# Latent attention: one head's keys for two 512-token chunks made by two neighbouring matmuls into the lower and upper half of one PSUM bank

## The diff under test

Two chunks share one task and one bank. Two matmuls with the same 64 weight columns write partitions 0 to 63 and 64 to 127 of the bank; ScalarE reads them out with two copies, VectorE with two subtractions, each of 64 x 512 as before. A semaphore of its own (`upper_hi`) tells VectorE that the first copy is done. A head has two `k` tasks in place of four: one in its tick 0 and one in tick 1, where two stood in each.

```diff
-            return [[("q", h), ("k", h, 0), ("k", h, 1)], [("r", h), ("k", h, 2), ("k", h, 3)],
+            return [[("q", h), ("k", h, 0)], [("r", h), ("k", h, 1)],
                     vs[0:2] + mx[0:1], vs[2:4] + mx[1:2], mx[2:4], mx[4:6], mx[6:8], [("row", h)]]
...
+        HALVES = ((0, slice(0, NOPE)), (1, slice(NOPE, P)))
+        def key_columns(i, part):
+            first = (2 * i + part) * 512
+            return slice(first, first + 512)
...
 ScalarE, keys(task)
-                    act.activation(k[h % 2][0][0:NOPE, i * 512:(i + 1) * 512], J[n % 2][0:NOPE, :], ACT.Copy)\
-                        .then_inc(j_act, 1)
+                    for part, r in HALVES:
+                        act.activation(k[h % 2][0][0:NOPE, key_columns(i, part)], J[n % 2][r, :], ACT.Copy)\
+                            .then_inc(j_act if part else upper_hi, 1)
...
 VectorE, keys(task)
-                    dve.wait_ge(j_act, n + 1)
-                    dve.tensor_tensor(k[h % 2][1][0:NOPE, at], J[n % 2][0:NOPE, :],
-                                      k[h % 2][0][0:NOPE, at].bitcast(F32), ALU.subtract).then_inc(j_dve, 1)
+                    dve.wait_ge(upper_hi, h * 2 + i + 1)
+                    for part, r in HALVES:
+                        at = key_columns(i, part)
+                        if part:
+                            dve.wait_ge(j_act, n + 1)
+                        last = dve.tensor_tensor(k[h % 2][1][0:NOPE, at], J[n % 2][r, :],
+                                                 k[h % 2][0][0:NOPE, at].bitcast(F32), ALU.subtract)
+                    last.then_inc(j_dve, 1)
...
 TensorE, keys(task)
-                    pe.matmul(J[n % 2][0:NOPE, :], wk[:, h * NOPE:(h + 1) * NOPE], ckvT[:, i * 512:(i + 1) * 512],
-                              start=True, stop=True).then_inc(j_ready, 1)
+                    for part, r in HALVES:
+                        last = pe.matmul(J[n % 2][r, :], wk[:, h * NOPE:(h + 1) * NOPE], ckvT[:, key_columns(i, part)],
+                                         start=True, stop=True)
+                    last.then_inc(j_ready, 1)
```

More of the change, by code:

```diff
@@ L1155, in stage_latent_attn @@
         j_ready, j_act, j_dve = m.sem("j_ready"), m.sem("j_act"), m.sem("j_dve")
+        upper_hi = m.sem("upper_hi")
         q_t, q_rot, qpe_hi, qpe_lo = (m.sem(n) for n in ("q_t", "q_rot", "qpe_hi", "qpe_lo"))
@@ L1545, in keys @@
                     _, h, i = task
-                    n, at = J_AT[task], slice(i * 512, (i + 1) * 512)
-                    dve.wait_ge(j_act, n + 1)
-                    dve.tensor_tensor(k[h % 2][1][0:NOPE, at], J[n % 2][0:NOPE, :],
-                                      k[h % 2][0][0:NOPE, at].bitcast(F32), ALU.subtract).then_inc(j_dve, 1)
+                    n = J_AT[task]
+                    dve.wait_ge(upper_hi, h * 2 + i + 1)
[6 more added lines that the diff above has]
+                    last.then_inc(j_dve, 1)
                 def values(task):
@@ L1752, in maximum @@
                     pe.wait_ge(qpe_hi, h + 1)
-                    pe.wait_ge(j_act, J_AT["k", h, (hi - 1) // 512] + 1)
+                    pe.wait_ge(j_act, J_AT["k", h, (hi - 1) // 1024] + 1)
                     if h < 2:
@@ L1789, in scores @@
                         pe.wait_ge(a_out, A_AT["row", h] + 1)
-                        pe.wait_ge(j_dve, J_AT["k", h, NK - 1] + 1)
+                        pe.wait_ge(j_dve, J_AT["k", h, NK // 2 - 1] + 1)
                         pe.wait_ge(qpe_lo, h + 1)
```

## The computation

```python
B_HEADS, B_NOPE, B_ROPE, B_VDIM, KV_LORA, SEQ = 8, 64, 32, 64, 128, 2048

def _mla_prompt(q_nope, q_pe, c_kv, k_pe, w_uk, w_uv):
    k_nope = jnp.einsum('bsc,chd->bshd', c_kv, w_uk)      # the keys of the change
    v = jnp.einsum('bsc,chd->bshd', c_kv, w_uv)
    ...
    def one(args):
        qn, qp, i = args
        s = (jnp.einsum('bqhd,bkhd->bhqk', qn, k_nope)
             + jnp.einsum('bqhr,bkr->bhqk', qp, k_pe)).astype(jnp.float32) * MLA_SCALE
        s = jnp.where(kpos[None, :] <= qpos[:, None], s, -jnp.inf)
        p = jax.nn.softmax(s, axis=-1).astype(v.dtype)
        return jnp.einsum('bhqk,bkhd->bqhd', p, v)
```

## Where the time went without the edit

| | before |
|---|---|
| time, median of 3 runs | 830.45 us (828.36 to 833.66) |
| span of the profiled execution (core 6, the slowest) | 827.1 us |
| spans of the 8 cores in it | 818.6 to 827.1 us |
| TensorE matmul busy, whole span | 728.6 us (88%) |
| VectorE, ScalarE, GpSimd busy | 50%, 42%, 21% |
| key matmuls (L1694), 64 records for 32 chunks | 35.4 us busy |

### Its profile

One profiled execution on the slowest core, in us unless ns is written; L12 is line 12 of the kernel. 1 busy time (PEld: TensorE's weight loads), 2 busy tenths in 40 slices (PEclk: granted clock), 3 DMA queues, 4 the chain that ended last, 5 costly groups with the idle time before them and its releaser, 6 DMA issues. The chain is left out here.

```text
span 827.1 us, 13175 instructions; the slowest of 8 cores (818.6 to 827.1 us)
## 1 busy us (share of the span) xinstructions
PE 728.6 (88%) x4876; PEld 641.7 (78%) x4876; DVE 414.1 (50%) x918; ACT 347.5 (42%) x765; POOL 175.9 (21%) x195
## 2 busy tenths in 40 slices
PE   1799999989999999899999479987998999686896
PEld 1699999879999998899999246756776789555783
DVE  2675564322333235454555365788665753424443
ACT  3665664433322324434433316543554554203422
POOL 0011111210010101211111433244363453101340
PEclk9999999999999999999999869988999998798899
DMA  8655544485837634885441340111242110076711
GB/s 209 179 153 155 154 132 106 116 221 101 163 81 155 132 82 118 177 192 137 107 114 22 92 137 27 25 27 26 53 150 55 52 26 1 6 180 178 229 53 53
DMA packets 70775, 90.46 MB, mean 109 GB/s; under 512 B 9754, under 2 KB 55698, under 8 KB 70406
## 3 DMA queue, kind: packets, MB, share of 16 engines
q1 hardware_dynamic: 63624, 57.11, 27.0%
q0 software_dynamic: 6000, 30.80, 15.5%
q10 hardware_dynamic: 1088, 1.70, 0.8%
HBM read 84.31 MB, written 16.30 MB: 122 GB/s over the span
## 5 line engine op out<-in xcount | busy, mean ns | idle before, releaser
L107 PE MATMUL dil_J<-early_xT_hi,dil_w_hi 128*128 128x260 f32 (+5 forms) x480 | 160.8, 335 | 3.5 <-DVE dil_w_lo L892 3.5
L108 PE MATMUL dil_J<-early_xT_lo,dil_w_hi 128*128 128x260 f32 (+5 forms) x480 | 150.2, 313 | 0.0
L109 PE MATMUL dil_J<-early_xT_hi,dil_w_lo 128*128 128x260 f32 (+5 forms) x480 | 150.0, 313 | 0.0
L107 PEld LDWEIGHTS dil_J<-early_xT_hi,dil_w_hi 128*128 128x128 f32 x480 | 91.2, 190 | 7.4 <-DVE dil_w_lo L892 3.7
L108 PEld LDWEIGHTS dil_J<-early_xT_lo,dil_w_hi 128*128 128x128 f32 x480 | 91.1, 190 | 3.5
L109 PEld LDWEIGHTS dil_J<-early_xT_hi,dil_w_lo 128*128 128x128 f32 x480 | 91.0, 190 | 1.9
L1347 POOL TENSOR_TENSOR mla_p_lo<-mla_p,mla_p_hi 128x512 fp32r<-128x512 f32 (+1 forms) x64 | 69.9, 1101 | 103.1 <-ACT mla_p_hi L1444 102.9
L107 PE MATMUL front_gp<-early_xT_hi,front_w_hi 128*128 128x260 f32 x192 | 56.0, 292 | 2.2 <-ACT all_gates L353 2.2
L438 DVE TENSOR_TENSOR front_w_lo<-early_raw,front_w_hi 128x1024 fp32r<-128x1024 f32 x24 | 29.3, 1224 | 50.7 <-ACT front_w_hi L346 50.7
L108 PE MATMUL front_gp<-early_xT_lo,front_w_hi 128*128 128x260 f32 x192 | 54.6, 284 | 0.0
L109 PE MATMUL front_gp<-early_xT_hi,front_w_lo 128*128 128x260 f32 x192 | 54.1, 282 | 0.0
(11 more groups left out here) (303 smaller groups left out, 1931.5 us busy)
## 6 DMA issues: line engine op xcount, KB each, us to landing
early_raw<-in_w_in POOLq DMA_DIRECT2D x26, 512.0 KB, 4.7
dil_raw<-in_w_in SPq DMA_DIRECT2D x18, 512.0 KB, 5.7
front_xin<-in_x SPq DMA_DIRECT2D x16, 512.0 KB, 4.7
early_raw<-in_w_in SPq DMA_DIRECT2D x16, 512.0 KB, 5.8
out_oraw<-in_w_out SPq DMA_DIRECT2D x8, 512.0 KB, 4.3
out_win_sample<-in_state_win POOLq DMA_DIRECT2D x2, 1984.0 KB, 15.6
mla_window<-scr_hs SPq DMA_DIRECT2D x12, 256.0 KB
mla_window<-in_state_win SPq DMA_DIRECT2D x9, 256.0 KB
```

Source lines behind the costliest of these rows:

```text
L107: pe.matmul(out, w[0], x[0], start=first, stop=False)
L108: pe.matmul(out, w[0], x[1], start=False, stop=False)
L109: return pe.matmul(out, w[1], x[0], start=False, stop=last)
```

## Measured

Change in run time: -0.79%.

| | before | after |
|---|---|---|
| time, median (lowest to highest) | 830.45 us (828.36 to 833.66), 5 runs | 823.97 us (822.73 to 825.11), 4 runs |
| ratio, 95% interval | | 0.9921, 0.9895 to 0.9946 |
| span of the profiled execution, slowest core | 827.1 us | 822.1 us |
| spans of the 8 cores in it | 818.6 to 827.1 us | 809.3 to 822.1 us |
| mean granted TensorE clock, by core | 0.950 to 0.959 | 0.918 to 0.946 |

Runs in which the cores of one die had a lower clock than the others (among them one of the kernel after, 856.85 us, and three of four in the experiment that moves VectorE's division) are left out of every comparison.

A forecast was written before the change was run, and what follows sets the result against it. TensorE was taken to set the pace, running scores, values and side tasks in one order. The terms summed to a gain of 5 us without overlap, 10 to 14 with, middle 9 us: 821 us, range 811 to 831.

The forecast's parts named there:

- A wait of about 1.1 us a head vanishes: In tick 0, the second key chunk's wait for the queries' read-out goes: about 1.1 us in seven heads, 7.7 us.
- The matmuls of a pair may overlap: Key matmuls in different column halves overlap: 0.46 to 0.93 us in 16 pairs, 7 to 15 us; chance one in two.
- Perhaps a third of the gain is waited out: In later ticks the maxima wait for VectorE, busy 19.40 of 25 us; perhaps a third of the gain is waited out.
- The forecast of 9 us less: Whole kernel: the middle of 5 us gained without overlap and 10 to 14 us with it, giving 821 us.
- The price forecast for the other side: ScalarE's copies ahead of the exponentials, both readers in one bank: scores and maxima slip 0.6 us in 16 pairs; 835 us.

## Review

### Why the time fell, and why by 6.5 us where TensorE saved 21

The main cause: with the two chunks of a pair next to each other, the wait for the queries' bank between them is gone (1.1 us a head) and the two matmuls run at the same time in two column halves (1.00 us a pair in place of 1.86). TensorE saves about 21.3 us by that, an estimate at full clock; some 5.8 us arrive at the end of the stage (244.4 to 238.6 us, mean of the cores) and 6.5 in the kernel's time (830.45 to 823.97 us, ratio 0.9921, 0.9895 to 0.9946). The rest is waited out within a few microseconds, or lost because TensorE, which now stands still more in some heads, runs longer at half clock.

Heads are counted from 0. A head is 8 ticks of work, and its ticks also make the next head's queries and keys and, in every second head, values; these pass through two PSUM banks in turn.

Point by point, as the prediction had it:

- *A wait of about 1.1 us a head vanishes, 7.7 us in all.* Right at full clock, high in sum. With the pair in one bank but its matmuls kept from overlapping, heads at full clock became 1.1 and 0.8 us shorter. Over the whole kernel that alone was worth 0.4% (ratio 0.9964), about 3 of the 7.7 us. Where a head starts at half clock the first chunk runs on into the wait: TensorE stood idle for it 4.9 us in all before, mean of the cores.
- *The matmuls of a pair may overlap, one chance in two, 0.46 to 0.93 us a pair.* They overlap nearly in full: 0.86 us a pair, 1.00 against 1.86 us, in one bank and in two (1.01). The Trainium skill's page TensorEngine Tiling (Array Packing) (Tiling Modes, Key Properties) states that tiles operate independently and that different tiles can execute matmuls in parallel. The trace agrees.
- *Perhaps a third of the gain is waited out where the maxima wait for VectorE; 10 to 14 us remain with overlap.* This step failed. A third for the waits was about right in size, but not at the maxima, and a second loss, to the clock, was put at nothing: it took about 9 us.
- *The forecast of 9 us less, 6.5 measured.* The nearness is partly luck. The 9 us are a middle between 5 without overlap and 10 to 14 with it (two thirds of the stated terms give 15 at the upper end). With the overlap that was found, 0.86 us a pair, the same sum gives 14 us, over twice what came.

How the loss divides can be read from TensorE's time between the first scores and the last product with the values, mean of the 8 cores in one execution each. The last column is an estimate: 0.86 us less for each pair that overlaps, plus half of the change in time at half clock (and 4.6 us for the fillers, which are told below).

| us, against the kernel before | idle | working | working, estimated |
|---|---|---|---|
| the change | -0.5 | -2.7 | -12.0 + 10.3 = -1.7 |
| the change, its pairs kept from overlapping | -3.3 | +1.3 | +2.1 |
| kernel before, overlap alone, in tick 1 | +2.7 | -2.8 | -6.0 + 2.4 = -3.6 |
| the change, fillers in a wait of every second head | -2.1 | -3.9 | -12.0 + 4.6 + 3.4 = -4.0 |
| the change, VectorE's division moved later | -1.7 | -7.6 | -12.0 + 4.8 = -7.2 |
| the change, second buffer for the sample windows | -0.5 | -2.4 | -12.0 + 10.9 = -1.1 |
| kernel before, second buffer for the sample windows | +1.0 | +3.5 | +4.4 |

The two terms give the working time within 1.3 us in all seven rows. So of the 19.7 us that the 7 heads should have saved (7.7 of wait, 12.0 of overlap) 3.2 arrived, about 7 do not show as less idle time, and about 9 went into half clock.

The first loss is the next wait. TensorE's idle time hardly changed, 19.7 to 19.2 us: the 4.9 us for the queries' bank went, but waits for the keys' read-out by VectorE rose from nothing to 2.7 us and those for GpSimd from 0.7 to 1.6. The wait that the prediction named, for the maxima, stayed at 9.2 and 9.3 us. In heads with full clock 1.9 us of 2.8 arrived (25.6 to 23.7 us). With the overlap alone, in tick 1 only, nothing arrived (ratio 1.0009): the value matmuls, which come next, waited 0.69 us for VectorE to read the keys out of their bank. The same wait stands in the kernel after (timeline of its core 7, head 3):

```profile
584.33 1.08 PE L1708 MATMUL mla_J<-all_ckvT,all_wk 128*64 128x512 f32 x4
...
586.78 1.11 PE L1720 MATMUL mla_J<-late_wv,all_ckvT 128*128 128x128 f32 x8
588.58 1.13 PE L1720 MATMUL mla_J<-late_wv,all_ckvT 128*128 128x128 f32 x8 [0.69 <-DVE mla_k_lo L1560]
```

The second is the clock, which the prediction did not have. In the heads TensorE's time at half clock went from 19.3 to 39.8 us, mean of the cores: 9.3 us more in head 4, 9.6 more in heads 0 to 2. Head 4 shows it best: it has no values to make, so TensorE soon stands ahead of its helpers. The timeline of core 7 after, all engines:

```profile
611.64 0.99 POOL L1366 DMA_INDIRECT late_pages<-in_cache_kpe,mla_table  x1 [0.27 <-issue]
612.63 5.01 POOL L1354 TENSOR_TENSOR mla_p_lo<-mla_p,mla_p_hi 128x512 fp32r<-128x512 f32 x4
614.08 0.36 PE L1838 MATMUL mla_O<-mla_p_hi,mla_v_hi 128*128 128x256 f32 x1 [0.93 <-POOL mla_p_lo L1354]
...
616.11 1.82 DVE L1599 TENSOR_TENSOR all_gates<-mla_u,mla_inv 64x256 f32<-64x256 f32 x1
...
617.96 0.89 DVE L1576 TENSOR_REDUCE mla_part<-mla_A 128x1 f32<-128x384 f32 x2
618.67 0.47 PE L1775 MATMUL mla_A<-mla_k_hi,mla_q_hi 97*128 97x512 f32 x1 [1.51 <-DVE mla_part L1576]
```

GpSimd has just issued the gathers of the pages and works off four remainders in a row, so TensorE waits 0.93 us for it. VectorE's division of the last head's output meets that run and takes 1.82 us in place of the 0.42 of before. The maxima come late, TensorE waits another 1.51 us, and then its granted clock falls. The kernel before has the second of these waits alone (its core 2):

```profile
620.12 0.47 PE L1760 MATMUL mla_A<-mla_k_hi,mla_q_hi 97*128 97x512 f32 x1 [1.27 <-DVE mla_part L1563]
```

The stretches around it, first core 2 before, then core 7 after:

```profile
615.00:620.00 5.00, 3.86 (x31) 3.63 (x29) 4.47 (x7) 3.06 (x5) 3.16 (x3) 1.00 0.95 396
620.00:633.00 13.00, 11.92 (x75) 9.14 (x76) 8.18 (x18) 4.79 (x12) 6.11 (x6) 1.00 0.24 81
```

```profile
615.00:620.00 5.00, 3.49 (x28) 3.26 (x27) 4.47 (x7) 1.86 (x3) 2.64 (x3) 0.98 0.99 301
620.00:633.00 13.00, 13.00 (x51) 10.84 (x53) 4.44 (x11) 2.83 (x8) 5.24 (x6) 0.50 0.35 124
```

After the change TensorE was busy 3.49 of 5 us, then 13 us at 1.2 GHz. Over the cores head 4 went from 23.9 to 26.7 us where it should have gained.

The waits of all cores at this place fit together:

- Before, each of the eight cores had the one wait for the maxima, 1.26 to 1.30 us, and none of their clocks fell there.
- After, six cores had both waits, 0.93 to 1.65 us for GpSimd and then 1.51 to 1.54 us, and all six fell: five for 13.7 us, one for 3.4. The other two fell for 3.4 us at a first wait of 1.42 and 2.44 us.
- With five matmuls that nobody reads put into the second wait, seven cores had the first wait (0.88 to 1.20 us) and 0.37 to 0.39 us of the second, and none fell there; the eighth fell for 3.4 us at a first wait of 1.47 us. The head's half clock went from 10.2 to 3.4 us and the head from 26.7 to 24.6 us, though it had more to do.
- With VectorE's division moved out of the way, all eight had the first wait (0.88 to 1.99 us) and not the second, and none fell there (one run). Half clock in the head was 4.7 us.

So it was TensorE's standing still that brought the fall there. In both of the last two cases the half clock that is left comes, but for that one core, 18 to 21 us into the head, by a wait for GpSimd's remainders: 1.2 to 2.3 us with the fillers, 2.6 to 4.4 us with the division moved. That the clock takes part, and is no mere companion of the waits, also shows in the kernel before with a second buffer for its sample windows: after the same wait of 2.2 us on all eight cores, head 4 took 23.7 us on three of them without half clock, and 29.9 to 30.6 us on five that had it. A rival for the start, GpSimd's wait for the sample windows, fell: without that wait the changed kernel still had a division of 1.4 us, beside other work of GpSimd, and 11.9 us of half clock in head 4.

Open is why some cores lose 13.7 us to the clock in a head and others 3.4 or none after the same waits, and what starts the added half clock in heads 0 to 2, which no run took apart.

The price forecast for the other side, 0.6 us a pair because both reads of a bank stand ahead of the exponentials, did not show: heads at full clock became shorter by 1.9 and 1.8 us, and TensorE's matmuls waited for the exponentials 1.2 us in all, against 1.0 before.

### What to carry to other kernels

Two matmuls of 64 output rows that stand next to each other can share the array if they go to different halves of the output partitions; look first for the wait that keeps them apart, here two banks used in turn, since overlap alone brought nothing here. Before counting a saving on TensorE in full, follow the next thing it waits for, and compare the granted clock by stretch: here TensorE got ahead of its helpers, stood still, and about 9 of 21.3 us went into half clock. When a stretch is as busy as before but runs fewer instructions, look at its granted clock first: here it was 0.73.

### What the runs showed of the hardware

- Column halves overlap nearly in full, for float32 with its two records a matmul: 1.00 us for a pair in one bank, 1.01 in two banks, 1.86 to 1.96 when they cannot.
- VectorE's product of two tiles in on-chip memory took 1.8 to 3.3 us in place of 0.42 when it met a run of GpSimd's subtractions, on all eight cores after the change and on none before (0.42 to 0.47). On core 7 it ended 0.29 us after GpSimd's run of four (617.93 and 617.64 us), on core 4 0.30 us after it (617.84 and 617.54). The Trainium skill's page SBUF — State Buffer (Who interferes with whom) says that a VectorE instruction with two SBUF inputs contends with a GpSimd instruction that reads SBUF. The trace agrees.
- Two waits of TensorE of 0.93 and 1.51 us, with 3.1 us of work between them, were followed by 13.7 us at 1.2 GHz, in which it was busy nearly throughout (13.00 of 13 us); on another core waits of 1.23 and 1.54 us by 3.4 us. A wait of 1.26 to 1.30 us alone was followed by no fall on eight cores, one of 2.20 us by a fall on five of eight.
